# Request order of expert weights and norm rows in a two-layer diffusion step

**Trace summary.** The page is one execution under the profiler, slowest core; times in us unless marked ns, Lnnn a source line. Parts: engine busy times, 40 slices in busy tenths (PEclk is TensorE's granted clock), DMA queues, the critical chain, the costliest instruction groups (busy, mean ns, idle before and its releaser), DMA issues.

```text
span 1130.9 us, 13367 instructions
## 1 busy us (share of the span) xinstructions
PE 1046.6 (93%) x4516; PEld 499.8 (44%) x4516; DVE 511.9 (45%) x1188; ACT 316.7 (28%) x546; POOL 98.4 (9%) x169
## 2 busy tenths in 40 slices
PE   6999999999989999999979999999979999999995
PEld 3444544344543433333445656645553433333342
DVE  2274232335664555455564123222766355455555
ACT  1353311221341222221233334341243122222123
POOL 4000000012330000000005000000430000000000
PEclk9999999999889999999989999999959999999997
DMA  9994446494788999999864314213489799999983
GB/s 368 421 410 185 195 196 236 192 384 193 288 304 323 385 417 422 422 422 422 363 250 165 127 58 142 70 42 121 145 303 368 304 420 421 416 422 420 422 326 119
DMA packets 51307, 328.11 MB, mean 290 GB/s; under 512 B 6144, under 2 KB 8784, under 8 KB 14528
## 3 DMA queue, kind: packets, MB, share of 16 engines
q1 hardware_dynamic: 44672, 299.92, 65.9%
q0 software_dynamic: 4832, 20.68, 5.0%
q10 hardware_dynamic: 1760, 6.94, 1.6%
HBM read 320.64 MB, written 6.88 MB: 290 GB/s over the span
## 4 chain that ended last, share of the span: by engine, by line
PE 47%; DMA 36%; DVE 8%; ACT 5%; issue 2%; SPq 1%; DVEq 0%; ACTq 0%; POOL 0%; PEldq 0%
PE bank L795 33%; DMA ring<-in_w_moe 17%; DMA region<-in_w_moe 16%; PE bank L1261 4%; PE bank L821 2%; PE bank L1278 2%; PE bank L1285 1%; DMA ring<-in_w_out 1%; DVE zT L1956 1%; DMA ring<-in_w_mod 1%; PE bank L1320 1%; PE bank L837 1%; DVE lstat L1959 1%; PE bank L1312 1%; DVE region L2084 1%
## 5 line engine op out<-in xcount | busy, mean ns | idle before, releaser
L795 PE MATMUL bank<-ring,hT 128*128 128x512 f32 x336 | 148.2, 597 | 0.8 <-ACT region L1561 0.8
L1261 PE MATMUL bank<-ring,region 128*64 128x512 f32 x512 | 116.4, 596 | 12.4 <-DMA ring<-in_w_moe 10.9
L1278 PE MATMUL bank<-ring,region 128*64 128x512 f32 x512 | 116.7, 599 | 1.3 <-ACT region L1816 0.9
L795 PEld LDWEIGHTS bank<-ring,hT 128*128 128x128 f32 x336 | 63.0, 190 | 78.9 <-issue 76.7
L795 PE MATMUL bank<-ring,region 128*128 128x512 f32 x192 | 85.4, 597 | 4.9 <-ACT region L1774 1.6
L1826 ACT ACTIVATE hi<-region 128x512 fp32r<-128x512 f32 x60 | 37.8, 630 | 173.3 <-DVE region L2414 173.3
L2414 DVE TENSOR_TENSOR region<-bank,region 128x512 f32<-128x512 f32 x60 | 41.5, 692 | 86.6 <-PE bank L1278 86.2
L795 PE MATMUL bank<-hT,ring 128*128 128x384 f32 x224 | 75.8, 491 | 1.1 <-DMA ring<-in_w_in 1.1
L1285 PE MATMUL bank<-hi,onehot 128*128 128x512 f32 x180 | 73.8, 410 | 0.0
L2409 DVE TENSOR_TENSOR region<-region,bank 128x256 f32<-128x256 f32 x32 | 13.5, 421 | 129.4 <-ACT region L1812 129.4
L1261 PEld LDWEIGHTS bank<-ring,region 128*64 128x64 f32 x512 | 37.9, 137 | 76.8 <-issue 75.0
(11 more groups left out here) (357 smaller groups left out, 1425.7 us busy)
## 6 DMA issues: line engine op xcount, KB each, us to landing
ring<-in_w_moe SPq DMA_DIRECT2D x137, 1024.0 KB, 9.0
ring<-in_w_mod SPq DMA_DIRECT2D x42, 1024.0 KB, 11.0
ring<-in_w_in SPq DMA_DIRECT2D x21, 1024.0 KB, 8.0
zT<-in_w_moe SPq DMA_DIRECT2D x16, 1024.0 KB, 10.5
st<-in_w_moe SPq DMA_DIRECT2D x16, 1024.0 KB, 14.1
hT<-in_w_moe SPq DMA_DIRECT2D x16, 1024.0 KB, 12.3
region<-in_w_moe SPq DMA_DIRECT2D x16, 1024.0 KB, 14.7
region<-in_w_mod SPq DMA_DIRECT2D x5, 1024.0 KB, 14.7
```

The source lines that it names most:

```text
L795: ins = pe.matmul(out, lhsT, rhs, start=start, stop=stop, skip_group_check=True)
L1261: ins = pe.matmul(bank[6][u * CAP:(u + 1) * CAP, :], xs[:, k, u * CAP:(u + 1) * CAP], places[u][:, at:at + 2 * DE], start=k == 0, stop=k = ...
L1278: ins = pe.matmul(bank[6 + y][u * CAP:(u + 1) * CAP, :], turned[:, f, u * CAP:(u + 1) * CAP], w, start=f == 0, stop=f == FE - 1, skip_grou ...
```

**Starting point.**

| | before |
|---|---|
| median of 3 runs | 1137.83 us |
| lowest, highest | 1131.78, 1138.8 us |
| the profiled execution, its own time | 1132.64 us |
| its span | 1130.9 us |
| TensorE busy | 1046.6 us (93%) |
| DMA moved | 328.11 MB, mean 290 GB/s |
| weight requests for `ring` from `w_moe`, issue to landing | 9.0 us (median) |

**Computes.**

```python
def _hier_moe(h, ...):                       # D_MODEL 1024, D_EXPERT 256, 32 experts, fp32
    ...                                      # comb: routing weights, two experts a token
    a = jnp.einsum("nd,edf->nef", hf, w_gate)
    u = jnp.einsum("nd,edf->nef", hf, w_up)
    hid = jax.nn.silu(a) * u * comb[..., None].astype(h.dtype)
    return jnp.einsum("nef,efd->nd", hid, w_down).reshape(B, T, D)
...
x_lat = _layernorm(DN_ALPHA * x_lat + mod_l[:, :, 5] * _hier_moe(h_l, *moe_args), ln_g[l, 1], ln_b[l, 1])
```

**Change tried.** SyncE requests the up pieces of pair i+2 ahead of the down pieces of pair i, where it requested those of pair i+1 ahead of them. From pair 6 on, `held_back` puts one more of the up pieces behind the down pieces every second pair, up to four, so that at pair 12 the order is that of before. The loop of the issuing engine is unrolled. The request for the norm rows of the second layer norm waits for the last additions (`comb_done`), where it waited for the last up product and the landing of the last down pieces.

```diff
+UP_ORDER = [(i, j, u) for i in range(4, NPAIR) for j in range(2) for u in range(G)]
+
+def held_back(i):
+    return min(4, max(0, (i - 4) // 2))
...
-                def up_weights(i, odd):
-                    for u in range(G):
+                def up_piece(i, j, u):
+                    if j == 0:
                         sp.wait_ge(used[0], G * i + (g0 + u - 2 * G + 1))
-                        into(odd_up[0][u] if odd else ring[:, u, 0, :], i, u, 0)
-                    sp.wait_ge(S["gu_ready"], i + (p0 - 1))
-                    for u in range(G):
-                        into(odd_up[1][u] if odd else ring[:, u, 1, :], i, u, 1)
+                    else:
+                        sp.wait_ge(S["gu_ready"], i + (p0 - 1))
+                    into(odd_up[j][u] if i % 2 else ring[:, u, j, :], i, u, j)
+
+                def up_weights(i):
+                    for j in range(2):
+                        for u in range(G):
+                            up_piece(i, j, u)
...
-                up_weights(2, False)
+                up_weights(2)
                 down_weights(1)
-                up_weights(3, True)
-                down_weights(2)
-                with sp.Fori(2, NPAIR // 2) as k:
-                    up_weights(2 * k, False)
-                    down_weights(2 * k - 1)
-                    up_weights(2 * k + 1, True)
-                    down_weights(2 * k)
+                up_weights(3)
+                sent = 0
+                for i in range(2, NPAIR - 1):
+                    due = min(len(UP_ORDER), 2 * G * (i - 1) - held_back(i))
+                    for what in UP_ORDER[sent:due]:
+                        up_piece(*what)
+                    sent = due
+                    down_weights(i)
...
             def bring_affine(x):
                 if x % 2:
-                    pool.wait_ge(S["gu_ready"], (x // 2 + 1) * NPAIR)
-                    for u in range(G):
-                        pool.wait_ge(last_down[u], 16 * (x // 2 + 1))
+                    pool.wait_ge(S["comb_done"], (x // 2 + 1) * NPAIR)
                 pool.dma_start(ln_row[:, :, :], ...)
```

**Forecast.** The prediction took weight transfers to set the pace in both layers' expert loops. Holes of 7.0 and 7.6 us, 14.6 us together, were taken as 13.5 us of gain, giving 1124 us, range 1116 to 1134.

**Effect.** Change in run time: -1.4%.

| | before | changed |
|---|---|---|
| first comparison, median | 1138.32 us (4 runs) | 1118.95 us (4 runs, 1118.1 to 1122.88) |
| ratio, 95% interval | | 0.9857 [0.9829, 0.9885] |
| second comparison, later, on one chip | 1133.61 us (13 runs) | 1120.76 us (4 runs, 1119.14 to 1122.26) |
| ratio, 95% interval | | 0.9880 [0.9844, 0.9917] |
| the profiled execution: its own time, span | 1132.64, 1130.9 us | 1119.49, 1117.7 us |

By the ratios the kernel is 1.2 to 1.4% faster; the medians of the two comparisons lie 19.4 and 12.9 us apart. Between the two profiled spans the difference is 13.2 us, which the traces let us place.

The account below looks back on a forecast made before the run.

Parts of the forecast that it names:

- What held up the transfers: Start of each expert loop: up pieces stand behind down pieces awaiting the pair before, though their buffers come free from 881.2 us.
- The size: Filling the dry stretch is worth 7.0 us in layer 0 and 7.6 us in layer 1, 14.6 together, taken as 13.5.
- That TensorE can take it up: In the expert loops TensorE waits 11.0 + 10.9 us for weights, about 11 us per layer, so it can use the gain.
- That a filled hole is enough: In both expert loops, reordering a full queue gains nothing; only the filled dry stretches count, 14.6 us together.
- The way to no gain: In the expert loops, down pieces behind four up pieces land late and TensorE stalls; time near 1138 us, or 1142.
- The norm rows: Requesting them later frees the queue for the extra experts, worth at most the 1.1 us that one waits.

**Why the prediction came out, and the step that missed.**

The main cause of the measured time is that the new order fills a stretch near the start of each expert loop in which no weights were moving, and then gives that lead back a piece at a time, so that TensorE leaves the pace of the transfers. Filling it alone is not enough. With the request order of before put back and all else of the change kept, the kernel took 1134.14 us against 1135.68 us for the kernel before, ratio 0.9984 [0.9961, 1.0007]. The DMA share of that stretch was 0.63 again instead of 1.01. What the way back is worth stands below, beside the step that missed.

**What held up the transfers: right.** The forecast read the hole as requests stuck behind a down request whose buffer was not free. In the trace before, SyncE asked for nothing between 875.91 and 891.75 us, though the up buffers came free from about 881 us on. With the change the up pieces go out from 874.81 us on. The Trainium skill, "DMA: Bandwidth & Descriptors", section "Anatomy of one DMA — SWDGE (gpsimd) path", says that a DMA engine never waits on a semaphore and that the wait happens on the issuing sequencer before dispatch. The trace agrees: the queue emptied (DMA share 0.00 from 888 to 892 us) while requests that could have run stood behind one that could not.

**The size: the sum came out, in part by luck.** 7.0 and 7.6 us of hole were forecast as 13.5 us of gain and a time of 1124 us; the medians were 1118.95 and 1120.76 us. In the two profiled executions the loops became 7.9 and 7.8 us shorter, and the spans differ by 13.2 us. In a later execution of the changed kernel the loops were 195.4 and 196.2 us instead of 193.4 and 193.8, so a single trace fixes the gain to some 2 us a loop. The ratios of the two comparisons, 0.9857 and 0.9880, are 16 and 14 us. The luck is that the sum priced the filled hole alone: the same hole filled without the way back was worth nothing that can be measured, as told below.

**That TensorE can take it up: right.** It waited 21.9 us for up weights before and 3.5 us after, and through seven pairs it runs at its own pace of 13.92 us instead of 14.96 us. Seven times that difference is 7.3 us, as much as the hole: the transfers that ran early are worth time only in pairs that run faster than the transfers. The forecast put the landings 14.7 us apart; that is how long a piece took from its request to its landing, and from landing to landing it was 14.96 us. No term of the sum used it.

**That a filled hole is enough: wrong.** The forecast said that reordering a full queue gains nothing, and its sum left out the taking back of the lead. That was the step that missed. With the lead kept to the last pair, the hole near the start was filled just as well, and yet the kernel took 1133.58 us, ratio 0.9987 [0.9963, 1.0010]: TensorE then waited ahead of the down product 12 times in layer 1's loop, ran at 14.9 us a pair all the way, and the queue ran dry at the end instead, with a DMA share of 0.07, 0.03 and 0.00 from 1066 to 1072 us. With the whole lead taken back in one step at pair 12, the queue ran dry there (0.31 from 1030 to 1040 us) and the kernel took 1133.0 us, where the changed kernel on the same chip took 1120.76 us. In the changed kernel every piece that is held back lets the down pieces come one transfer of about 2.5 us earlier, every second pair; before the change the transfers fell behind TensorE by 14.96 - 13.92 = 1.04 us a pair, 2.1 us in two. The way back spends the lead at about that rate, and in layer 1's loop the queue stayed full (0.99 to 1.01 from 880 to 1060 us in two executions) while TensorE was busy 20.00 of 20 us from 960 to 1040 us. The 12 us between the one-step kernel and the changed one hang on the way back alone, the only thing in which they differ. That this rate is the best one was not tested; with only two of the four pieces put ahead, and given back a piece at a time from pair 10 on, the kernel took 1122.76 us, too near the changed kernel to tell apart.

**The way to no gain: half right.** It was to be down pieces that land after TensorE wants them. They do: TensorE waits 6.7 us in all ahead of the down product for its pieces or for no releaser that the profile shows, 0.3 us before. With the lead kept to the end it waited 11.1 us there in each layer's loop, and no gain was the outcome. Up to 1060 us, though, no late buffer held up the transfers (DMA share 1.01 to 1.02 from 880 us on); the lead was lost at the end, where only down pieces were left and each waited for the one set of down buffers.

**The norm rows: nothing seen.** At most 1.1 us was allowed for. With the new order alone and the norm rows requested as before, the kernel took 1121.9 us, ratio 0.9872 [0.9831, 0.9912], level with the changed kernel. TensorE waited for an extra expert's weights once in each profiled execution: 1.1 us ahead of an up product before the change, 0.9 us ahead of a down product after it. A difference of a microsecond would not show between these runs.

**What to carry to other kernels.**

Where one engine issues all transfers in order and the DMA share falls below 1 inside a loop that is otherwise bound by transfers, look for the request that waits for its buffer and put ahead of it those that need not wait. The transfers won are a loan: here they turned into time only where the order then gave way a piece at a time, at about the rate at which the transfers fall behind, so that what TensorE needs next comes next. A share of 1.01 does not show that; the busy time of the consuming engine beside it does (18.1 to 19.2 of 20 us with the lead kept to the end, 20.00 with it given back).

**What the runs showed of the hardware that was not expected.**

A wait of about 2 us of TensorE cost nearly as much again in one place, and longer waits elsewhere did not. In the profiled execution of the kernel that has the new order but requests the norm rows as before, one pair's down weights landed late. The timeline of TensorE shows the wait in brackets, and the stretches show the granted clock (the third figure from the end):

```profile
902.17 5.35 PE L1291 MATMUL bank<-ring,region 128*64 128x512 f32 x16 [2.06 <-DMA ring<-in_w_moe]
907.33 3.63 PE L1274 MATMUL bank<-ring,region 128*64 128x512 f32 x16
```

```profile
900.00:902.00 2.00, 0.11 (x1) 0.00 (x0) 0.00 (x0) 0.00 (x0) 0.00 (x0) 1.00 1.00 418
902.00:904.00 2.00, 1.83 (x6) 0.74 (x8) 0.00 (x0) 0.00 (x0) 0.00 (x0) 0.56 1.02 422
904.00:906.00 2.00, 2.00 (x8) 0.67 (x6) 0.15 (x1) 0.00 (x0) 0.00 (x0) 0.58 1.03 426
906.00:908.00 2.00, 2.00 (x12) 0.86 (x10) 0.98 (x2) 0.63 (x1) 0.00 (x0) 1.00 0.97 406
```

TensorE was idle for 2.06 us, and then the granted clock was 0.56 and 0.58 for some 4 us, near the lower of its two levels, 1.2 GHz. The sixteen matmuls of the down product took 5.35 us instead of 3.65, so the late pieces cost 2.06 + 1.70 = 3.8 us. In the profiled execution of the changed kernel the longest wait for weights was 1.8 us, and the granted clock stayed at 1.00 in every stretch of 20 us from 340 to 560 us and from 840 to 1100 us. The length of the wait alone does not tell the two cases apart. With two of the four pieces put ahead, TensorE waited 2.42 us for an up piece of layer 0's last pair (until 548.29 us), and with the lead taken back in one step 2.48 us for one of layer 1's last pair (until 1073.37 us); both times the granted clock stayed at 1.00 in every stretch of 2 us around the wait. What decided it is open.
